# Normed rows by one VectorE operation and transposed by DMA, x loaded ahead of the weights, in a hybrid decoder layer

**Profile.** One profiled execution on the slowest core, in us unless ns is written; L12 is line 12 of the kernel. 1 busy time (PEld: TensorE's weight loads), 2 busy tenths in 40 slices (PEclk: granted clock), 3 DMA queues, 4 the chain that ended last, 5 costly groups with the idle time before them and its releaser, 6 DMA issues.

```text
span 1728.7 us, 29110 instructions; the slowest of 8 cores (1723.3 to 1728.7 us)
## 1 busy us (share of the span) xinstructions
PE 1692.9 (98%) x8506; PEld 779.4 (45%) x8506; DVE 942.6 (55%) x1288; ACT 799.0 (46%) x1596; POOL 495.7 (29%) x901
## 2 busy tenths in 40 slices
PE   4999999999999999999999999999999999999998
PEld 2444444444444444444444444444444444444443
DVE  1535454553645453554855737647467386474672
ACT  3546464554546465534533515425345154352451
POOL 3120202121120202133423414424234143242340
PEclk9999999999999999999999999999999999999999
DMA  8951020202011120389822011020120110201201
GB/s 162 187 120 54 33 86 25 99 25 98 20 59 52 40 78 25 93 135 211 153 69 86 1 61 62 26 98 2 50 74 1 61 62 25 98 1 50 74 1 49
DMA packets 43322, 116.96 MB, mean 68 GB/s; under 512 B 3488, under 2 KB 3616, under 8 KB 43168
## 3 DMA queue, kind: packets, MB, share of 16 engines
q1 hardware_dynamic: 27552, 84.69, 13.9%
q0 software_dynamic: 15616, 30.41, 11.5%
HBM read 103.55 MB, written 41.94 MB: 84 GB/s over the span
## 4 chain that ended last, share of the span: by engine, by line
PE 97%; DMA 2%; DVE 0%; issue 0%; SPq 0%; ACT 0%; POOLq 0%; ACTq 0%; POOL 0%; DVEq 0%
PE ps L479 35%; PE ps L354 27%; PE ps L408 18%; PE ps L395 6%; PE ps L445 3%; PE ps L450 3%; PE ps L386 2%; PE ps L346 2%; PE ps L366 1%; DMA s_hnT<-hT 1%; DMA s_X<-x 1%; PE ps L427 1%; DVE s_nT L662 0%; SPq L916 0%; DVE s_X L773 0%
## 5 line engine op out<-in xcount | busy, mean ns | idle before, releaser
L479 PE MATMUL ps<-s_hnT,s_W 128*128 128x512 bf16 x2816 | 611.4, 380 | 2.5 <-DMA s_hnT<-hT 2.5
L758 DVE SCALAR_TENSOR_TENSOR s_tmp<-ps,s_cst,s_tmp 128x511 f32<-128x511 f32 x704 | 478.6, 743 | 122.7 <-POOL s_tmp L890 101.7
L354 PE MATMUL ps<-s_nT,s_W 128*128 128x512 bf16 x2112 | 475.9, 381 | 1.9 <-DVE s_nT L662 1.9
L479 PEld LDWEIGHTS ps<-s_hnT,s_W 128*128 128x128 bf16 x2816 | 275.8, 98 | 335.3 <-issue 5.3
L628 ACT ACTIVATE s_tmp<-ps,s_cst 128x512 f32<-128x512 f32 x352 | 241.0, 687 | 227.0 <-PE ps L479 221.7
L354 PEld LDWEIGHTS ps<-s_nT,s_W 128*128 128x128 bf16 x2112 | 202.8, 98 | 252.1 <-issue 22.3
L882 POOL TENSOR_TENSOR s_actT<-s_tmp,s_tmp 128x512 bf16<-128x512 f32 x176 | 224.3, 1275 | 137.4 <-ACT s_tmp L615 130.9
L735 DVE TENSOR_TENSOR s_tmp<-ps,s_tmp 128x512 f32<-128x512 f32 x128 | 87.7, 691 | 209.9 <-PE ps L445 181.9
L598 ACT ACTIVATE s_tmp<-ps,s_cst 128x512 f32<-128x512 f32 x128 | 87.1, 687 | 157.9 <-PE ps L354 151.4
L846 POOL TENSOR_TENSOR s_mergedT<-s_tmp,s_tmp 128x512 bf16<-128x512 f32 x64 | 80.9, 1265 | 250.9 <-DVE s_tmp L735 250.9
L501 ACT ACTIVATE s_tmp<-s_X 128x1024 bf16<-128x1024 f32 x32 | 33.8, 1057 | 252.8 <-DVE s_X L769 252.8
(11 more groups left out here) (73 smaller groups left out, 1425.8 us busy)
## 6 DMA issues: line engine op xcount, KB each, us to landing
s_X<-x SPq DMA_DIRECT2D x32, 512.0 KB, 6.4
h<-s_X SPq DMA_DIRECT2D x32, 512.0 KB, 2.6
s_X<-h SPq DMA_DIRECT2D x32, 512.0 KB, 6.6
out<-s_X SPq DMA_DIRECT2D x32, 512.0 KB, 2.6
s_W<-wst POOLq DMA_DIRECT2D x24, 512.0 KB, 15.3
s_W<-wst POOLq DMA_DIRECT2D x12, 768.0 KB, 32.9
hT<-s_hT SPq DMA_DIRECT2D x32, 256.0 KB, 2.0
s_hnT<-hT SPq DMA_DIRECT2D x8, 1024.0 KB, 5.3
```

The lines of the kernel that those rows point to most:

```text
L354: ins = pe.matmul(bank(key), ap[:, kc * 128:(kc + 1) * 128], nT[:, kc, :], start=kc == 0, stop=kc == 7)
L479: ins = pe.matmul(bank(key), W[:, m, kc * 128:(kc + 1) * 128], hnT[:, :, kc, :], start=kc == 0, stop=kc == 7)
L758: dve.scalar_tensor_tensor(out=a[:, lo:T], in0=bank(("up", t, m))[:, 0:T - lo], scalar=cc(C_FW + m * 3 + kk), in1=a[:, lo:T], op0=ALU.mult ...
```

**Timings so far.**

| | us |
|---|---|
| median of 3 runs | 1726.58 |
| lowest and highest of them | 1726.29, 1727.65 |
| the profiled execution, its own time | 1730.32 |
| its span, slowest core (core 7) | 1728.7 |
| spans of its 8 cores | 1723.3 to 1728.7 |
| granted TensorE clock, mean of each core | 0.997 to 0.999 |

**Reference program.**

```
xn     = rms_norm(x, mix_norm)                      # over the 1024 channels
proj   = xn @ w_in + b_in                           # q, k, v, cb, cc, cx, ga, gc
attn   = sliding_window_attention(q, k, v, sinks)   # 8 heads, window 128
conv   = cb * causal_conv3(cc * cx)
merged = sigmoid(ga) * (attn @ wa) + sigmoid(gc) * (conv @ wc)
h      = x + merged @ w_out
hn     = rms_norm(h, ffn_norm)
up     = causal_conv3(hn @ w_up)                    # 2 x 2816 channels
out    = rms_norm(h + (silu(gate) * val) @ w_down, final_norm)
```

**Patch.**

- Norms of x for tiles 1 to 7 and of all h: VectorE makes `xsb[s]` from float32 rows in one operation, times the root and times a row vector of norm weights (`G1`, `G2`, the weights repeated on every partition, loaded from `cst`). ScalarE's scaling and the copies from PSUM are gone.
- `xsb[s]` of x is turned by a DMA of SP from SBUF to `nT` (`turn_x`), after the last gate column of the tile has been read. `xsb[s]` of h is stored as rows (`store_hn`), and `load_hn` turns it while it loads. TensorE no longer transposes but for the first tile of x. The order of the PSUM banks loses those places.
- VectorE makes the rows of x in gate columns 3 to 6, and those of h at the start of the next tile. The squares' unused output goes to `PT` instead of `xsb`.
- Start: x goes ahead of `cst` (now 163 KB instead of 675 KB), the weight loads all wait until x has come, VectorE scales two pieces and ScalarE two, and TensorE multiplies zeros meanwhile: 18 times before, and 2 to 5 times after each piece. `G1` and `G2` (512 KB each) come behind the loads of tile 1's x; the final norm's weights take the place of `G1` at the end of the mixer pass.
- In the last mixer tile, w_up loads 15 to 21 wait until the first turned rows of h have landed.

The diff, cut:

```diff
             order.extend([("ga", t, c), ("gc", t, c), ("ab", t, c), ("vb", t, c)])
-            if t > 0 and c < 4:
-                order.append(("hx", t - 1, c))
         for s in range(NSUB):
-            if s == 3 and t + 1 < ntiles:
-                order.append(("nx", t + 1, 3))
             order.extend([("wo", t, s, 0), ("wo", t, s, 1)])
-            if s < 3 and t + 1 < ntiles:
-                order.append(("nx", t + 1, s))
     for t in range(ntiles):
         for j in range(22):
             order.extend([("up", t, 2 * j), ("up", t, 2 * j + 1)])
-            if t == 0 and j in (2, 4, 6, 8):
-                order.append(("hx", ntiles - 1, (j - 2) // 2))
         for s in range(NSUB):
             order.extend([("dd", t, s, 0), ("dd", t, s, 1)])
     return {key: u for u, key in enumerate(order)}, order
...
+            pe.wait_ge(set_done, 3)
+            pe.wait_ge(zero_done, 1)
+            warm(18)
             pe.wait_ge(cbf_in, 16)
-            pe.wait_ge(set_done, 3)
             for s in range(NSUB):
-                rows_transpose(("nx", 0, s), n_row("x", 0, s))
+                key = ("nx", 0, s)
+                pe.wait_ge(*normed("x", 0, s))
+                pbf = bank(key).bitcast(BF16)
+                for kc in range(8):
+                    ins = pe.transpose(pbf[:, kc * 128:(kc + 1) * 128], xsb[s][:, kc * 128:(kc + 1) * 128], ident)
+                ins.then_inc(full(key)[0], 1)
+                warm(2 + s)
             for t in range(ntiles):
-                pe.wait_ge(nT_done, 4 * t + 4)
+                if t == 0:
+                    pe.wait_ge(nT0_done, 4)
+                else:
+                    for s in range(NSUB):
+                        pe.wait_ge(nT_in[s], 16 * t)
...
-                    if t > 0 and c < 4:
-                        rows_transpose(("hx", t - 1, c), n_row("h", t - 1, c))
...
-                    if t < L:
-                        rows_transpose(("nx", t + 1, s - 1), n_row("x", t + 1, s - 1))
-                        if s == 3:
-                            rows_transpose(("nx", t + 1, 3), n_row("x", t + 1, 3))
                     for hh in range(2):
                         wout(t, s, hh, range(8))
...
-                            ins = pe.matmul(bank(key), W[:, m, kc * 128:(kc + 1) * 128], hnT[:, :, kc, :], start=kc == 0, stop=kc == 7)
+                            ins = pe.matmul(bank(key), W[:, m, kc * 128:(kc + 1) * 128], hnT[:, kc, :], start=kc == 0, stop=kc == 7)
                         ins.then_inc(full(key)[0], 1)
-                    if t == 0 and j in (2, 4, 6, 8):
-                        s = (j - 2) // 2
-                        rows_transpose(("hx", L, s), n_row("h", L, s))
                 pe.wait_ge(act_done, 22 * t + 19)
                 down(t, 0, 0, range(0, 19))
...
             def x_square(t, s):
                 r = row_slot(t, s)
                 act.wait_ge(x_in[r], 16 * (t // 2 + 1))
...
-                square("x", t, s, X[:, r, :], xsb[s][:])
-
-            def x_scale(t, s):
-                scale("x", t, s, X[:, row_slot(t, s), :])
+                if t > 0:
+                    act.wait_ge(*full(("dn", t - 1, 3)))
+                square("x", t, s, X[:, r, :], junk(s) if t > 0 else xsb[s][:])
...
+                act.wait_ge(*full(("dn", t, 3)))
                 if t < L:
-                    act.wait_ge(*full(("nx", t + 1, s)))
-                else:
-                    act.wait_ge(*full(("hx", t - 1, s)))
-                square("h", t, s, X[:, row_slot(t, s), :], xsb[s][:])
-
-            def h_scale(t, s):
-                scale("h", t, s, X[:, row_slot(t, s), :])
+                    act.wait_ge(sq_done, n_row("x", t + 1, s))
+                square("h", t, s, X[:, row_slot(t, s), :], junk(s))
...
-                        if gq >= 2:
-                            act.wait_ge(*full(("dn", t if qb >= 2 else t - 1, (qb - 2) % 4)))
+                        if qb >= 2:
+                            act.wait_ge(*full(("dn", t, qb - 2)))
+                        elif t > 0:
+                            act.wait_ge(sq_done, n_row("h", t - 1, 3))
...
+            x_scale(2)
+            x_scale(3)
+            act.wait_ge(cst_in, 16)
...
                     if t < L and 1 <= c <= 4:
                         x_square(t + 1, c - 1)
-                    if t < L and 3 <= c <= 6:
-                        x_scale(t + 1, c - 3)
-                h_square(t, 0)
-                h_square(t, 1)
-                h_scale(t, 0)
-                h_square(t, 2)
-                h_scale(t, 1)
-                h_square(t, 3)
-            h_scale(L, 2)
-            h_scale(L, 3)
+                for s in range(NSUB):
+                    h_square(t, s)
...
             def x_rows(t, s):
-                key = ("nx", t, s)
-                dve.wait_ge(*full(key))
-                if t > 0:
-                    dve.wait_ge(*full(("gc", t - 1, 7)))
-                dve.tensor_tensor(out=nT[:, :, s * 128:(s + 1) * 128],
-                                  in0=bank(key).bitcast(BF16).rearrange("p (k t) -> p k t", k=8),
-                                  in1=cc(C_G1, 8).unsqueeze(2).to_broadcast([128, 8, 128]), op=ALU.mult).then_inc(nT_done, 1)
+                r = row_slot(t, s)
+                dve.wait_ge(rs_done, n_row("x", t, s))
+                dve.wait_ge(x_in[r], 16 * (t // 2 + 1))
+                if t == 1:
+                    dve.wait_ge(*full(("nx", 0, s)))
+                else:
+                    dve.wait_ge(hn_out[s], 16 * (t - 1))
+                dve.scalar_tensor_tensor(out=xsb[s][:], in0=X[:, r, :], scalar=rs[:, s:s + 1], in1=G1[:],
+                                         op0=ALU.mult, op1=ALU.mult).then_inc(xs_done, 1)
 
             def h_rows(t, s):
-                key = ("hx", t, s)
-                dve.wait_ge(*full(key))
-                if 4 * t + s >= 2:
-                    dve.wait_ge(hT_out[s % 2], 16 * ((4 * t + s) // 2))
-                dve.tensor_tensor(out=hT[s % 2][:], in0=bank(key).bitcast(BF16).rearrange("p (k t) -> p k t", k=8),
-                                  in1=cc(C_G2, 8).unsqueeze(2).to_broadcast([128, 8, 128]), op=ALU.mult).then_inc(hT_done, 1)
+                dve.wait_ge(rs_done, n_row("h", t, s))
+                dve.wait_ge(h_done, 8 * t + 2 * s + 2)
+                if t < L:
+                    dve.wait_ge(nT_in[s], 16 * (t + 1))
+                else:
+                    dve.wait_ge(hn_out[s], 16 * t)
+                dve.scalar_tensor_tensor(out=xsb[s][:], in0=X[:, row_slot(t, s), :], scalar=rs[:, 4 + s:5 + s], in1=G2[:],
+                                         op0=ALU.mult, op1=ALU.mult).then_inc(xs_done, 1)
...
+            for s in range(2):
+                dve.wait_ge(rs_done, n_row("x", 0, s))
+                dve.wait_ge(x_in[s], 16)
+                dve.tensor_scalar(out=xsb[s][:], in0=X[:, s, :], scalar1=rs[:, s:s + 1], scalar2=0.0,
+                                  op0=ALU.mult, op1=ALU.add).then_inc(x0v_done, 1)
...
+                if t == 1:
+                    dve.wait_ge(g2_in, 16)
+                if t > 0:
+                    for s in range(NSUB):
+                        h_rows(t - 1, s)
...
+                    if t == 0 and c == 3:
+                        dve.wait_ge(g1_in, 16)
+                    if t < L and 3 <= c <= 6:
+                        x_rows(t + 1, c - 3)
                 for s in range(NSUB):
-                    if t < L and s > 0:
-                        x_rows(t + 1, s - 1)
-                        if s == 3:
-                            x_rows(t + 1, 3)
                     wout(t, s)
+                    if t == L and s > 0:
+                        h_rows(L, s - 1)
+            h_rows(L, 3)
...
-            for n in range(4):
-                load_mixer(n)
-            for s in range(NSUB):
-                root("x", 0, s)
-            for s in range(NSUB):
-                pool.wait_ge(x_in[s], 16)
-            for n in range(4, len(MIX_LOADS)):
+            pool.memset(PT[0][:, 0:512], 0.0).then_inc(zero_done, 1)
+            root("x", 0, 0)
+            root("x", 0, 1)
+            pool.wait_ge(x_in[3], 16)
+            load_mixer(0)
+            root("x", 0, 2)
+            load_mixer(1)
+            root("x", 0, 3)
+            for n in range(2, len(MIX_LOADS)):
                 load_mixer(n)
...
-                        for j in {0: (7, 8, 9), 1: (10, 11), 2: (12,), 3: (13, 14), 4: (15,), 5: (16, 17), 6: (18,), 7: (19, 20)}[c]:
+                        for j in {0: (7, 8, 9), 1: (10, 11), 2: (12,), 3: (13, 14)}.get(c, ()):
                             load_up(j)
                 for s in range(NSUB):
                     root("h", t, s)
-            load_up(21)
+            pool.wait_ge(hn_in, 16)
+            for j in range(15, 22):
+                load_up(j)
...
-                        pool.wait_ge(*full(("hx", L, 3)))
+                        for s in range(NSUB):
+                            pool.wait_ge(hn_out[s], 16 * ntiles)
```

(83 more changed lines are left out.)

73 lines of the change are left out of this document (37 added, 36 removed).

**Forecast.** TensorE, busy 98% of the span with 97% of the chain, was taken as the bound. 1726.6 - 26.8 (transposes) - 0.8 (FFN wait) - 1.6 (start) = 1697.4, forecast 1697 us; range 1686 to 1740.

**After the run.** The edit saved 1.6% of the run time.

The changed kernel takes **1699.62 us** (median of 5 runs), the one before 1726.58 on the same chip: a ratio of 0.9842, 95% interval 0.9829 to 0.9854. The forecast was 1697. Runs in which the cores of one die had a lower clock are left out of the comparisons. The profiled execution took 1700.03 us; its slowest core (core 5) has a span of 1698.4 and the eight lie between 1696.5 and 1698.4.

The account below looks back on a forecast made before the run.

Parts of the forecast that it names:

- TensorE's transposes: On TensorE, 60 pieces of x and h transposes at 0.447 us each go, all on the path: 26.8 us less.
- The turns of x: Four 256 KB DMAs per tile replace TensorE's transposes; at plain-transfer cost, hidden within 15.0 us: no time added.
- The start: Tile 0: TensorE starts earlier but waits 8.5 us at w_out for late weights, plus slow clock: gains 1.6 us (-1.3 to 5.0).
- The FFN loads: First FFN tile: w_up loads 15 to 21 held for turned h, so TensorE's wait goes: 0.8 to 4.35 us saved.
- VectorE, ScalarE, POOL: New VectorE row operations fit in idle time; dropped scalings and PSUM copies were already hidden: cost and gain nothing.
- Slow turns: Rival: turning DMAs pay a small-packet price, TensorE waits for `nT` seven times and first `hnT` once: 1865 us; chance 0.22.
- The weights keep up: Rival at the start: the weight stream is no limit, all 12 us come, no slow clock: 1687 us; chance 0.08.

Follow-up runs that it names:

- the version in which they do: Changed kernel with tile 0's w_out split in halves, first weight load ahead of the second root, `G2` loaded behind tile 1's turns: 1687.9 us, 0.9759.

**Why the prediction was right, and where it was not.**

- **TensorE's transposes**, 26.8 us: measured 27.5 by putting them back, and a mixer tile of 93.3 us where it was 96.9, 8 x 0.45 less. Right, and the whole of the gain.
- **The turns of x**, hidden: right, as no wait names them. Their time was taken from plain transfers of 2.0 us; it is 3.2 alone and 7.3 for four, against the 15.0 allowed. The Trainium skill, "Advanced Engine Details and Errata", X-Bar Transpose (TRN2), says that transposing is as fast as regular DMA. Here 3.2 us stand against 2.0 and 7.6 against 5.3, so it took 1.4 to 1.6 times as long. The block time that the Trainium skill has in "VectorE: DVE Perf Modes", The three transpose paths, gave an estimate of 42 us for a tile if one block follows another. The 32 blocks of four turns took 7.3, 0.23 us each, so here they overlap. (At that estimate the sum of the prediction comes to 1726.6 + 8 x 27 - 29 = 1914, not 1905; nothing hangs on it.)
- **The start**, +1.6 us: the mis-sized term. The mechanism held: a later weight stream, a wait at w_out that eats the earlier start, and a slow clock behind it. Its sizes: POOL issued the first load at 12.55, not 11.1, and the last weights came 1.4 later than forecast (108.4 for 107.0), so the stream between them was as worked out. w_out began at 108.7 instead of 107.0, and the slow clock cost 2.7 instead of 1.85. Tile 1 begins at 125.20; before it was 126.03 with 1.8 us of transposes of w_out in it, so the start cost 1.0 us instead of bringing 1.6. These 2.6 us are what the forecast missed (1697.0 for 1699.6). The other miss had no price: the projections began at 21.7 for 18, and not for weights, but because the roots of pieces 2 and 3 stood behind weight loads on POOL, and the zeros, put at nothing, held them up once more (without them 20.0 on this core). So w_out was reached at 103.0, not 98.5, and the wait there was shorter than forecast, 5.7 for 8.5.
- **The FFN loads**: the wait is gone as forecast. What the text did not see is how much hung on it: holding the loads was read as saving 0.8 to 4.35 us, but with turned loads, without the hold, the kernel is slower than before (1.0050).
- **VectorE, ScalarE, POOL**, hidden: right, as none of them is waited for but at the start. One row moved that the text had left alone, POOL's add of the two gated products. The page after, beside 1265 ns in the kernel before, then that line in tile 2 and in the last tile (ns: least, median, most):

```profile
L856 POOL TENSOR_TENSOR s_mergedT<-s_tmp,s_tmp 128x512 bf16<-128x512 f32 x64 | 106.4, 1662 | 218.2 <-DVE s_tmp L742 218.2
...
L856 POOL TENSOR_TENSOR s_mergedT<-s_tmp,s_tmp x8: 1262/1720/2180, 263.0 to 299.0; 128x512 bf16<-128x512 f32 x8
...
L856 POOL TENSOR_TENSOR s_mergedT<-s_tmp,s_tmp x8: 1252/1259/1264, 729.6 to 765.6; 128x512 bf16<-128x512 f32 x8
```

  Four of the eight adds of tile 2 take 2.17 to 2.18 us, and just these four begin 0.2 us after a new operation of VectorE on the rows of x (1.27 us, two inputs in SBUF); the other four take 1.26, and so do all eight of the last tile, which has no rows of x to make. So the trace ties the loss, 0.9 us an add, to the two engines working at once; no experiment was made on it. It costs nothing here.
- **The rivals.** Slow turns: its place and rule were right (two more turns made it come true), its condition did not hold. It had two halves, small packets and a price for each, and the pages, the first line before and the others after, show which failed:

```profile
DMA packets 43322, 116.96 MB, mean 68 GB/s; under 512 B 3488, under 2 KB 3616, under 8 KB 43168
...
DMA packets 102119, 125.30 MB, mean 74 GB/s; under 512 B 66000, under 2 KB 66256, under 8 KB 101968
...
q1 hardware_dynamic: 86352, 93.08, 19.2%
```

  The small packets came, 66000 under 512 bytes where there were 3488. The price did not: the queue has 86352 - 27552 = 58800 packets more and took (0.192 x 1698.4 - 0.139 x 1728.7) x 16 = 1373 us of DMA engine time more. That is 0.02 us a packet, an estimate, as bytes changed too, where the rival took 0.14 from packets of other sizes. The weights keep up: 1687 was given for it, and the version in which they do took 1687.9, or 0.9759 x 1726.58 = 1685 on the scale of the first chip. It has three edits more than the change, so it bears out the mechanism rather than the number.

**What to carry to other kernels.**

Before pulling an engine's start forward, look for the next stream that it runs into: here 7.4 us gained at the start were all lost at w_out, and the redesign paid 8 us only once the stream's first issue, its last consumer and a transfer without haste were moved too. Work that leaves the bounding engine is worth its chain time, if the time allowed for its substitute is worked out and then tried by doubling it. Keep a turning DMA away from a queue of weight loads: alone it takes 1.4 to 1.6 times as long as a plain one, among them a single one of 1 MB made TensorE wait 6 to 38 us, by core.

**What was not expected of the hardware.**

A turning DMA holds its issuing queue: 1.25 us for 256 KB, 3.9 to 6.5 us for 1 MB, where a plain 1 MB load held it for 0.37. Beside converting weight loads of POOL's queue the same issues took up to 4.6 us, and 18.5 to 33.6. And TensorE's half clock after a wait of 5.7 us cost 2.7 us, as much as half of the wait itself.
